# Neighbourhood attention values with the probabilities stationary, and outputs transposed back

## The chip, the cores and the metric

The kernel runs on one core of a Trainium2 chip. The metric is the device time of one execution in microseconds (us). The core has TensorE (PE; its weight loads are shown as an engine PEld of their own), VectorE (DVE), ScalarE (ACT), GpSimd (POOL) and SyncE (SP), which here issues most of the transfers.

## The reference

Two transformer blocks on 512 tokens of width 1024 follow one another. The change lies in the second, in its neighbourhood attention: 16 heads of width 64 on a grid of 8 rows by 64 columns, with a context of 256 further keys. With 8 rows the window covers all rows, and 16 columns around the query. What is computed for each head, cut to what matters:

```python
s_loc = einsum('bqhd,biqjhd->bhqij', q_row, k_win) * scale + bias      # 8 x 16 neighbours
s_ctx = einsum('bqhd,bkhd->bhqk', q_row, k_ctx) * scale                # 256 context keys
p = softmax(concatenate([s_loc, s_ctx], axis=-1))
out = einsum('bhqij,biqjhd->bqhd', p_loc, v_win) + einsum('bhqk,bkhd->bqhd', p_ctx, v_ctx)
```

The result goes through the output projection (w_o, 1024 x 1024) and on to the feed-forward layer.

## The kernel before, in words

All products are made of high and low parts in the type fp32r: a value x is split into high = round(x) and low = x - high, and a product is high x high + high x low + low x high, three matmuls into one PSUM bank (`product`, L1765 to L1769). In `matmul(out, stationary, moving)` the second operand is loaded as weights, and the third streams through.

The attention runs in NA_G = 64 steps g; head is g // 4, and tau = g % 4 is a strip of 128 query tokens (8 rows by 16 columns). A strip meets 512 keys: two chunks of 128 local keys and two of context. Each engine has its own loop over g, written out by hand, and semaphores join them:

- TensorE: `na_transpose(g)` (four transposes of the exponentials, 128 x 128 each, into a bank), `na_scores(g + 4)` (two matmuls of 512 columns), `na_values(g - 1)` (four key chunks by three matmuls, 64 columns stationary, 128 queries moving). A head's output is feature-major, 64 partitions by 512 queries, in bank 6 or 7 by the head's parity.
- VectorE: the reciprocal of a step's denominator (`na_den_step`), bias and maximum for g + 3 (`na_max`), low part of the transposed probabilities (L1718).
- ScalarE: the exponential for g + 2 (`na_exp`, which sums the denominator along), high part of the transposed probabilities (L1086), and every fourth step a copy of a finished head's output to `q_raw` (`na_raw`), from strips to token order.
- GpSimd: `normalise(g + 1)` multiplies the exponentials of one step with their reciprocals before they are transposed; for each pair of heads `output_high` and `output_low` split q_raw into q_hi and q_lo. The last pair is split by ScalarE and VectorE instead (`na_last_high`, `na_last_low`).
- SP: loads per head of queries (`qd`), masked bias (`bias`), and per pair of heads of values (`vt_h`, `vt_l`).

Around the loop stand the last units of the qkv projection (with the first three score steps in the last one) and the output projection `na_o`, four units of 48 matmuls, whose first unit takes k = 0 to 7 as the pairs' parts are ready (`arrive`). ScalarE and VectorE split each unit's weights one unit ahead (`split_w`, L636 and L1128), after the loop's own instructions in their order.

Of the kernel before, what the change touches and what calls it, by code (L numbers as in the profile page):

```python
# [115 lines left out]
def program(nc, t, consts, out):  # L116
# [4 lines left out]
    with ctx:  # L121
# [125 lines left out]
        na_den, na_rden = small[:, 176:180], small[:, 180:184]  # L247
# [23 lines left out]
        vt_h = [place("vt_h0", G + 20992, [P, 10, P], F32R)] + [place(f"vt_h{b + 1}", 16384 + 1280 * b, [P, 10, P], F32R) for b in range(2)]  # L271
        vt_l = [place("vt_l0", G + 22272, [P, 10, P], F32R)] + [place(f"vt_l{b + 1}", 18944 + 1280 * b, [P, 10, P], F32R) for b in range(2)]
# [32 lines left out]
        def sem(name):  # L305
# [16 lines left out]
        vt_ps, vt_hi, vt_lo, vm_hi_done = sem("vt_ps"), sem("vt_hi"), sem("vt_lo"), sem("vm_hi_done")  # L322
# [30 lines left out]
        ns_ps, ns_max, ns_exp, ns_rden, ns_norm = (sem(n) for n in ("ns_ps", "ns_max", "ns_exp", "ns_rden", "ns_norm"))  # L353
        np_ps, np_h, np_l, no_ps, no_out, no_hi, no_lo, no_last_lo = (sem(n) for n in (
            "np_ps", "np_h", "np_l", "no_ps", "no_out", "no_hi", "no_lo", "no_last_lo"))
# [101 lines left out]
        def _(sp):  # L457
# [168 lines left out]
        def _(act):  # L626
# [346 lines left out]
            def na_exp(g):  # L973
# [3 lines left out]
                if g >= 4:  # L977
                    act.wait_ge(np_ps, g - 3)
                act.activation(sc[:, tau, :], bank(score_bank(g)), ACT.Exp, bias=na_nmax[:, tau:tau + 1], scale=-1.0,
                               accum_out=na_den[:, tau:tau + 1]).then_inc(ns_exp, 1)  # L980

            def na_raw(head):
                a, half = divmod(head, 2)
                act.wait_ge(no_ps, head + 1)
                if head == 2:
                    act.wait_ge(v_spill_hi[3], V_SPILLED)
                if head == 8:
                    act.wait_ge(v_spill_lo[3], V_SPILLED)
                rows = slice(64 * half, 64 * half + 64)
                act.activation(q_raw[rows, a, :].rearrange("p (r t c) -> p t r c", t=4, c=16),  # L990
                               bank(6 + half)[0:64, :].rearrange("p (t r c) -> p t r c", t=4, r=8), ACT.Copy).then_inc(no_out, 1)

            def na_last_high(half):
                act.wait_ge(no_ps, NA_HEADS - 1 + half)
                rows, a = slice(64 * half, 64 * half + 64), KT - 1
                act.activation(q_hi[rows, a, :].rearrange("p (r t c) -> p t r c", t=4, c=16),
                               bank(6 + half)[0:64, :].rearrange("p (t r c) -> p t r c", t=4, r=8), ACT.Copy).then_inc(no_out, 1)
# [84 lines left out]
            for g in range(NA_G):  # L1082
# [4 lines left out]
                if g % 4 == 1 and g > 4:  # L1087
                    if g // 4 < NA_HEADS - 1:
                        na_raw(g // 4 - 1)
                    else:  # L1090
                        na_last_high(0)
            na_last_high(1)
# [29 lines left out]
        def _(dve):  # L1122
# [477 lines left out]
            def na_den_step(g):  # L1600
                dve.wait_ge(ns_exp, g + 1)
                v.reciprocal(na_rden[:, g % 4:g % 4 + 1], na_den[:, g % 4:g % 4 + 1]).then_inc(ns_rden, 1)  # L1602

            def na_last_low(half):
                dve.wait_ge(no_out, NA_HEADS - 1 + half)
                rows, a = slice(64 * half, 64 * half + 64), KT - 1
                v.tensor_tensor(q_lo[rows, a, :].rearrange("p (r t c) -> p t r c", t=4, c=16),
# [777 lines left out]
```

## Time and profile before

| | |
|---|---|
| Time, median of 3 runs | 1675.33 us (1674.86 to 1676.63) |
| Span of the profiled execution | 1676.0 us; the profile gives no further time around it |
| TensorE busy over the span | 1629.4 us (97%) |
| VectorE, ScalarE, GpSimd busy | 983.1, 773.7, 182.7 us |
| Attention loop, first to last transposes | 1129.9 to 1245.5 us from the span's start |

A row of the timeline or of the chain gives start, duration, engine, and line of the code. Matmuls are pipelined: the duration of one contains its way through the array, and the pace is read from start to start. When work before a matmul still runs, its recorded start can be early and its duration longer.

### The profile page before, as it was taken

The numbers are of one execution on the slowest core, as the hardware profiler recorded it, in microseconds if no ns is written. First come the engines' busy times: TensorE is split into PE (matmuls) and PEld (weight loads), VectorE is DVE, ScalarE is ACT, GpSimd is POOL, SyncE is SP. The second block draws the span as 40 slices with busy tenths as digits, with TensorE's granted clock in tenths as the row PEclk, the third lists the DMA queues.
The fourth block names the chain that finished last, engine by engine and source line by source line (L and its number), as shares of the span: only waits on it lengthen the run. The fifth ranks groups of instructions, "written<-read, shape, count | busy, mean of one in ns | idle before, by whom it ended". The sixth has DMA issues, their size and how long they took to land.

```text
span 1676.0 us, 22095 instructions
## 1 busy us (share of the span) xinstructions
PE 1629.4 (97%) x8707; PEld 1383.9 (83%) x8707; DVE 983.1 (59%) x1282; ACT 773.7 (46%) x1111; POOL 182.7 (11%) x226
## 2 busy tenths in 40 slices
PE   7999999999999999999999999999998999999998
PEld 7878888889898788888886888998887788888887
DVE  5465554566555567777777667537864555335543
ACT  5334433244444456666555388626862333223320
POOL 3770000000000000000000000105750000000000
PEclk9999999999999999999999999999999899999999
DMA  8652123323324244475653221478743233333332
GB/s 254 218 178 58 50 76 101 129 98 128 124 88 139 75 133 125 153 209 172 201 160 113 92 73 55 163 216 236 200 124 94 68 87 87 98 104 97 92 92 79
DMA packets 258374, 211.12 MB, mean 126 GB/s; under 512 B 7827, under 2 KB 241662, under 8 KB 258286
## 3 DMA queue, kind: packets, MB, share of 16 engines
q1 hardware_dynamic: 243646, 162.40, 33.2%
q0 software_dynamic: 11456, 42.72, 7.4%
q10 hardware_dynamic: 3184, 4.77, 0.9%
q8 instruction: 62, 1.02, 0.3%
q14 instruction: 26, 0.21, 0.0%
HBM read 190.25 MB, written 22.76 MB: 127 GB/s over the span
## 4 chain that ended last, share of the span: by engine, by line
PE 85%; DVE 6%; ACT 5%; POOL 1%; issue 1%; DMA 1%; ACTq 0%; POOLq 0%; DVEq 0%; SPq 0%
PE ps L1767 26%; PE ps L1769 26%; PE ps L1768 26%; DVE w_lo L1128 2%; ACT w_hi L636 2%; PE ps L2186 1%; PE ps L1914 1%; POOL sc L2334 1%; ACT mod_tmp L791 1%; PE ps L2178 1%; PE ps L2179 1%; POOL q_lo L2343 1%; PE ps L1900 0%; DMA cst<-in_consts 0%; DMA qd<-q_scr 0%
## 5 line engine op out<-in xcount | busy, mean ns | idle before, releaser
L1767 PE MATMUL ps<-h_hi,w_hi 128*128 128x512 f32 x960 | 377.0, 393 | 5.1 <-DVE w_lo L1128 2.6
L1768 PE MATMUL ps<-h_lo,w_hi 128*128 128x512 f32 x960 | 375.0, 391 | 0.0
L1769 PE MATMUL ps<-h_hi,w_lo 128*128 128x512 f32 x960 | 374.7, 390 | 0.0
L1128 DVE TENSOR_TENSOR w_lo<-w_raw,w_hi 128x2048 fp32r<-128x2048 f32 (+1 forms) x135 | 288.8, 2140 | 115.7 <-ACT w_hi L636 115.3
L636 ACT ACTIVATE w_hi<-w_raw 128x2048 fp32r<-128x2048 f32 (+1 forms) x135 | 240.4, 1781 | 98.4 <-PE ps L1769 94.2
L1767 PEld LDWEIGHTS ps<-h_hi,w_hi 128*128 128x128 f32 x960 | 180.9, 188 | 44.8 <-DVE w_lo L1128 4.1
L1769 PEld LDWEIGHTS ps<-h_hi,w_lo 128*128 128x128 f32 x960 | 180.9, 188 | 38.0
L1768 PEld LDWEIGHTS ps<-h_lo,w_hi 128*128 128x128 f32 x960 | 181.1, 189 | 36.3
L1767 PE MATMUL ps<-xg_hi,w_hi 128*128 128x512 f32 x352 | 138.2, 393 | 2.4 <-DVE w_lo L1128 2.4
L1769 PE MATMUL ps<-xg_hi,w_lo 128*128 128x512 f32 x352 | 137.8, 391 | 0.0
L1768 PE MATMUL ps<-xg_lo,w_hi 128*128 128x512 f32 x352 | 137.6, 391 | 0.0
L1768 PE MATMUL ps<-a_lo,w_hi 128*128 128x512 f32 x352 | 137.1, 389 | 0.0
L791 ACT ACTIVATE mod_tmp<-mod_raw,small 128x256 f32<-128x256 f32 x256 | 105.4, 496 | 0.0
L2322 POOL DMA_DIRECT2D mod_raw<-in_l_w_mod x24 | 21.2, 886 | 746.3 <-DVE h_lo L1137 405.1
L1767 PEld LDWEIGHTS ps<-xg_hi,w_hi 128*128 128x128 f32 x352 | 66.4, 189 | 15.8 <-DVE w_lo L1128 2.8
L1769 PEld LDWEIGHTS ps<-xg_hi,w_lo 128*128 128x128 f32 x352 | 66.5, 189 | 14.2
L1768 PEld LDWEIGHTS ps<-xg_lo,w_hi 128*128 128x128 f32 x352 | 66.5, 189 | 13.1
L1768 PEld LDWEIGHTS ps<-a_lo,w_hi 128*128 128x128 f32 x352 | 66.1, 188 | 13.1
L2334 POOL TENSOR_TENSOR sc<-sc,small 128x512 f32<-128x512 f32 x64 | 66.4, 1040 | 49.4 <-DVE small L1602 49.4
L1767 PE MATMUL ps<-a_hi,w_hi 128*128 128x512 f32 x176 | 69.4, 394 | 1.7 <-DVE w_lo L1128 1.3
L1767 PE MATMUL ps<-an_hi,w_hi 128*128 128x512 f32 x176 | 68.7, 390 | 0.9 <-DVE w_lo L1128 0.9
L1769 PE MATMUL ps<-a_hi,w_lo 128*128 128x512 f32 x176 | 68.7, 390 | 0.0
(356 smaller groups left out, 3105.9 us busy)
## 6 DMA issues: line engine op xcount, KB each, us to landing
mod_raw<-in_l_w_mod POOLq DMA_DIRECT2D x24, 1024.0 KB, 7.9
w_raw<-in_w_ffn_in SPq DMA_DIRECT2D x44, 512.0 KB, 5.0
w_raw<-in_l_ffn_w_up SPq DMA_DIRECT2D x44, 512.0 KB, 4.5
w_raw<-in_w_in SPq DMA_DIRECT2D x40, 512.0 KB, 5.0
w_raw<-in_l_na_w_qkv SPq DMA_DIRECT2D x24, 512.0 KB, 4.6
w_raw<-in_w_mem_kv SPq DMA_DIRECT2D x16, 512.0 KB, 4.0
masked_scr<-mb POOLq DMA_DIRECT2D x16, 384.0 KB, 2.7
w_raw<-in_w_ffn_out SPq DMA_DIRECT2D x16, 384.0 KB, 3.7
```

Source lines behind the costliest of these rows:

```text
L636: act.activation(whi[s][:, 0:size], raw[s][:, 0:size], ACT.Copy).then_inc(w_hi, 1)
L791: last = act.activation(mod_tmp[:, k, :], mod_raw[c % 2][:, k, :], ACT.Copy, scale=silu_c[:, 8 * vec + k:8 * vec + k + 1])
L1128: v.tensor_tensor(wlo[s][:, 0:size], raw[s][:, 0:size], whi[s][:, 0:size].bitcast(F32), ALU.subtract).then_inc(w_lo, 1)
L1767: mm(o, w_h, x_h, start=first, stop=False, **kw)
L1768: mm(o, w_h, x_l, start=False, stop=False, **kw)
L1769: return mm(o, w_l, x_h, start=False, stop=last, **kw)
L1914: last = mm(z[:, zat[n] + (j - n) * P:zat[n] + zlen[n]], w, s[:, zat[j]:zat[j] + zlen[j]], start=False, stop=j == TT - 1, skip_group_check ...
L2178: mm(o, qd[head % 2][:, 0, P * tau:P * tau + P], keys, start=True, stop=False)
L2179: mm(o, qd[head % 2][:, 1, P * tau:P * tau + P], keys, start=False, stop=True).then_inc(ns_ps, 1)
L2186: last = nc.tensor.transpose(bank(prob_bank(g))[:, c * P:c * P + P], sc[:, g % 4, c * P:c * P + P], ident)
L2322: pool.dma_start(mod_raw[c % 2][:, :, :], w_mod[:, :, 256 * c:256 * c + 256]).then_inc(table_in[c % 2], 16)
L2334: pool.tensor_tensor(sc[:, g % 4, :], sc[:, g % 4, :], na_rden[:, g % 4:g % 4 + 1].to_broadcast([P, 512]), ALU.mult).then_inc(ns_norm, 1)
```

## The change

The values are computed the other way round. The transposed probabilities of a chunk (128 keys by 128 queries) become the stationary operand, and the values move: high and low values lie side by side in one tile (`vt`, [128, 2, 10, 128]), so that one matmul with np_hi stationary makes high x high and high x low in two column groups of 64, and a second with np_lo stationary adds low x high to the first group. A head's output is now token-major: 128 queries by four strips by (two groups of 64 features).

- `na_raw` copies the head's whole bank to `o_raw` (ScalarE).
- `output_rows` (GpSimd) adds the two groups, and multiplies with the reciprocal of the denominator. The exponentials are no longer normalised, and `na_transpose` waits for the exponential itself.
- `na_factors` (VectorE) makes the four reciprocals of a head in one instruction; denominators have eight columns for four.
- `na_output` (TensorE) transposes a pair of heads back to feature-major, four transposes into bank 7, after `na_values(g - 1)` of the steps g = 11, 19, ...; the last pair inside the first unit of `na_o`, at k = 3. In steps whose head is odd, `na_values` waits until bank 7 is copied out.
- `na_out` (ScalarE) copies that bank to q_raw, for the last pair to q_hi; `output_high`, `output_low` and `na_last_low` remain, the last for 128 partitions at once.

The diff, cut to its core:

```diff
-        vt_h = [place("vt_h0", G + 20992, [P, 10, P], F32R)] + [place(f"vt_h{b + 1}", 16384 + 1280 * b, [P, 10, P], F32R) for b in range(2)]
-        vt_l = [place("vt_l0", G + 22272, [P, 10, P], F32R)] + [place(f"vt_l{b + 1}", 18944 + 1280 * b, [P, 10, P], F32R) for b in range(2)]
+        vt = [place(f"vt{b}", off, [P, 2, 10, P], F32R) for b, off in enumerate((G + 20992, 16384, 18944))]
+        o_raw = [place(f"o_raw{b}", 23552 + 512 * b, [P, TT, 2, NA_DIM]) for b in range(2)]
+        o_tok = [place(f"o_tok{b}", G + 3072 + 512 * b, [P, TT, 2, NA_DIM]) for b in range(2)]
...
             def load_values(a):
...
-                for x, dst in enumerate((vt_h[values_of(a)], vt_l[values_of(a)])):
+                for x in range(2):
+                    dst = vt[values_of(a)][:, x]
...
             def na_exp(g):
+                if g >= 8 and tau == 0:
+                    act.wait_ge(ns_rden, g // 4 - 1)
...
             def na_raw(head):
                 act.wait_ge(no_ps, head + 1)
+                if head >= 2:
+                    act.wait_ge(no_rows, 2 * head - 2)
+                act.activation(o_raw[head % 2][:, :, :, :].rearrange("p t x d -> p (t x d)"), bank(6 + head % 2), ACT.Copy
+                               ).then_inc(no_raw, 1)
+
+            def na_out(a):
+                act.wait_ge(no_T, a + 1)
...
+                to, of = (q_raw, q_hi)[a == KT - 1], bank(7).rearrange("p (t r c) -> p t r c", t=4, r=8)
+                act.activation(to[:, a, :].rearrange("p (r t c) -> p t r c", t=4, c=16), of, ACT.Copy).then_inc(no_out, 1)
...
                 if g % 4 == 1 and g > 4:
+                    na_raw(g // 4 - 1)
+                if g % 8 == 4 and g > 8:
+                    na_out(g // 8 - 1)
+            na_raw(NA_HEADS - 1)
+            na_out(KT - 1)
...
+            def na_factors(head):
+                dve.wait_ge(ns_exp, 4 * head + 4)
+                if head >= 2:
+                    dve.wait_ge(no_rows, 2 * head - 2)
+                x = slice(4 * (head % 2), 4 * (head % 2) + 4)
+                v.reciprocal(na_rden[:, x], na_den[:, x]).then_inc(ns_rden, 1)
...
             for g in range(NA_G):
-                if 1 < g + 1 < NA_G:
-                    na_den_step(g + 1)
...
+                if g % 4 == 2:
+                    na_factors(g // 4)
...
             def na_transpose(g):
-                pe.wait_ge(ns_norm, g + 1)
+                pe.wait_ge(ns_exp, g + 1)
...
+                    elif a:
+                        pe.wait_ge(no_out, a)
                     if head >= 2:
-                        pe.wait_ge(no_out, head - 1)
+                        pe.wait_ge(no_raw, head - 1)
+                o = bank(6 + head % 2)[:, tau * P:tau * P + P]
                 for c in range(4):
                     chunk = chunk_of[tau][c] if c < 2 else 2 + c
-                    last = product(bank(6 + head % 2)[0:64, tau * P:tau * P + P], vt_h[x][:, chunk, cols], vt_l[x][:, chunk, cols],
-                                   np_hi[:, g % 2, c * P:c * P + P], np_lo[:, g % 2, c * P:c * P + P], c == 0, c == 3)
+                    keys = slice(c * P, c * P + P)
+                    mm(o.rearrange("p (x d) -> p x d", x=2), np_hi[:, g % 2, keys], vt[x][:, :, chunk, cols], start=c == 0, stop=False)
+                    last = mm(o[:, 0:NA_DIM], np_lo[:, g % 2, keys], vt[x][:, 0, chunk, cols], start=False, stop=c == 3)
...
+            def na_output(a):
+
+                pe.wait_ge(no_rows, 4 * a + 4)
+                for n in range(TT):
+                    last = nc.tensor.transpose(bank(7)[:, n * P:n * P + P], o_tok[a % 2][:, n, :, :].rearrange("p x d -> p (x d)"), ident)
+                last.then_inc(no_T, 1)
...
+                if g % 8 == 3 and g > 8:
+                    na_output(g // 8 - 1)
...
+            def head_outputs(k):
+
+                if k == 3:
+                    na_output(KT - 1)
...
+            pair_layer("na_o", q_hi, q_lo, arrive=head_outputs)
...
-            def normalise(g):
-                pool.wait_ge(ns_rden, g + 1)
-                pool.tensor_tensor(sc[:, g % 4, :], sc[:, g % 4, :], na_rden[:, g % 4:g % 4 + 1].to_broadcast([P, 512]),
-                                   ALU.mult).then_inc(ns_norm, 1)
+            def output_rows(head):
+
+                a, half = divmod(head, 2)
+                raw_o = o_raw[half]
+                pool.wait_ge(no_raw, head + 1)
+                pool.tensor_tensor(raw_o[:, :, 0, :], raw_o[:, :, 0, :], raw_o[:, :, 1, :], ALU.add).then_inc(no_rows, 1)
+                pool.wait_ge(no_rows, 2 * head + 1)
+                pool.wait_ge(ns_rden, head + 1)
+                if a >= 2:
+                    pool.wait_ge(no_T, a - 1)
+                factor = na_rden[:, 4 * half:4 * half + 4].rearrange("p (t o) -> p t o", o=1).to_broadcast([P, TT, NA_DIM])
+                pool.tensor_tensor(o_tok[a % 2][:, :, half, :], raw_o[:, :, 0, :], factor, ALU.mult).then_inc(no_rows, 1)
...
+            for head in range(NA_HEADS):
+                output_rows(head)
+                if head % 2 == 0 and head:
+                    output_high(head // 2 - 1)
+                    output_low(head // 2 - 1)
```

## Rows read from the trace of the kernel before

**Rows 1.** Page, busy time of TensorE; windows, busy time in the loop.
```profile
PE 1629.4 (97%) x8707; PEld 1383.9 (83%) x8707; DVE 983.1 (59%) x1282; ACT 773.7 (46%) x1111; POOL 182.7 (11%) x226
...
1125.00:1250.00 125.00, 115.99 (x1197) 103.77 (x1196) 94.53 (x258) 93.19 (x210) 78.51 (x78) 0.99 0.67 185
```

**Rows 2.** Chain of waits in the loop: start, length, what.
```profile
1142.19 6.01 DMA qd<-q_scr
...
1156.20 0.67 PE ps L2186 x4
...
1184.10 0.67 PE ps L2186 x4
...
1187.30 1.25 POOL q_lo L2343
...
1189.61 0.66 PE ps L2186 x4
...
1239.96 0.67 PE ps L2186 x4
...
1245.45 0.67 PE ps L2186 x4
```

**Rows 3.** Timeline of one loop step, TensorE.
```profile
1180.61 0.62 PE L2186 MATMUL ps<-cst,sc 128*128 128x128 f32 x4
...
1181.53 0.22 PE L1767 MATMUL ps<-np_hi,vt_h 128*64 128x128 f32 x1
...
1182.19 0.22 PE L1769 MATMUL ps<-np_hi,vt_l 128*64 128x128 f32 x1
...
1182.25 0.62 PE L2186 MATMUL ps<-cst,sc 128*128 128x128 f32 x4
```

**Rows 4.** Timelines elsewhere: 128 stationary columns (shape behind the star), few moving.
```profile
88.81 0.27 PE L1901 MATMUL ps<-qk_lo,qk_hi 64*128 64x128 f32 x1
88.92 0.27 PE L1902 MATMUL ps<-qk_hi,qk_lo 64*128 64x128 f32 x1
...
943.25 0.97 PEld L2134 LDWEIGHTS ps<-cst,sqacc 128*128 128x128 f32 x8
```

**Rows 5.** Timeline of the loop, ScalarE and VectorE back to back.
```profile
1180.25 0.59 ACT L990 ACTIVATE q_raw<-ps 64x512 f32<-64x512 f32 x1
...
1180.86 0.69 ACT L979 ACTIVATE sc<-ps,small 128x512 f32<-128x512 f32 x1
...
1182.02 0.69 ACT L979 ACTIVATE sc<-ps,small 128x512 f32<-128x512 f32 x1
...
1182.77 0.15 DVE L1602 RECIPROCAL small<-small 128x1 f32<-128x1 f32 x1
...
1184.15 0.15 DVE L1602 RECIPROCAL small<-small 128x1 f32<-128x1 f32 x1
```

**Rows 6.** Page, groups of instructions: the normalisation on GpSimd.
```profile
L2334 POOL TENSOR_TENSOR sc<-sc,small 128x512 f32<-128x512 f32 x64 | 66.4, 1040 | 49.4 <-DVE small L1602 49.4
```

**Rows 7.** Windows at the loop's start: PE busy; PEclk, DMA share, GB/s end it.
```profile
1140.00:1150.00 10.00, 7.86 (x80) 6.96 (x79) 6.98 (x21) 6.40 (x16) 5.79 (x6) 0.91 1.02 297
1150.00:1160.00 10.00, 9.93 (x103) 9.11 (x102) 6.78 (x21) 7.25 (x16) 5.27 (x6) 0.92 1.03 274
...
1146.00:1147.00 1.00, 0.20 (x2) 1.00 0.96 341
```

**Rows 8.** Timeline from the last values into the output projection.
```profile
1247.53 0.27 PE L1767 MATMUL ps<-np_hi,vt_h 128*64 128x128 f32 x1 [0.70 <-DVE np_lo L1137]
...
1248.29 0.45 PE L1767 MATMUL ps<-q_hi,w_hi 128*128 128x512 f32 x1
1248.49 0.59 ACT L996 ACTIVATE q_hi<-ps 64x512 fp32r<-64x512 f32 x1 [1.75 <-PE ps L1769]
...
1252.35 2.29 DVE L1128 TENSOR_TENSOR w_lo<-w_raw,w_hi 128x2048 fp32r<-128x2048 f32 x1 [1.89 <-ACT w_hi L636]
...
1259.26 0.39 PE L1767 MATMUL ps<-q_hi,w_hi 128*128 128x512 f32 x1
```

More of the change, by code:

```diff
@@ L352, in program @@
         bias_in = [sem(f"bias_in{b}") for b in range(3)]
[L353 to L355 removed]
+        ns_ps, ns_max, ns_exp, ns_rden = (sem(n) for n in ("ns_ps", "ns_max", "ns_exp", "ns_rden"))
+        np_ps, np_h, np_l, no_ps, no_raw, no_rows = (sem(n) for n in (
+            "np_ps", "np_h", "np_l", "no_ps", "no_raw", "no_rows"))
+        no_T, no_out, no_hi, no_lo, no_last_lo = (sem(n) for n in ("no_T", "no_out", "no_hi", "no_lo", "no_last_lo"))
         gs_zero, gs_done, gc_step, gl_done, gf_done, ga_hi = (sem(n) for n in (
@@ L978, in na_exp @@
                     act.wait_ge(np_ps, g - 3)
+                if g >= 8 and tau == 0:
+                    act.wait_ge(ns_rden, g // 4 - 1)
                 act.activation(sc[:, tau, :], bank(score_bank(g)), ACT.Exp, bias=na_nmax[:, tau:tau + 1], scale=-1.0,
-                               accum_out=na_den[:, tau:tau + 1]).then_inc(ns_exp, 1)
+                               accum_out=na_den[:, g % 8:g % 8 + 1]).then_inc(ns_exp, 1)
             def na_raw(head):
-                a, half = divmod(head, 2)
                 act.wait_ge(no_ps, head + 1)
-                if head == 2:
+                if head >= 2:
[4 more added lines that the diff above has]
+                act.wait_ge(no_T, a + 1)
+                if a == 1:
                     act.wait_ge(v_spill_hi[3], V_SPILLED)
-                if head == 8:
+                if a == 4:
                     act.wait_ge(v_spill_lo[3], V_SPILLED)
[L989 to L997, printed above, removed]
+                to, of = (q_raw, q_hi)[a == KT - 1], bank(7).rearrange("p (t r c) -> p t r c", t=4, r=8)
+                act.activation(to[:, a, :].rearrange("p (r t c) -> p t r c", t=4, c=16), of, ACT.Copy).then_inc(no_out, 1)
             def head_squares(i, job):
@@ L1598, in _, with na_last_low @@
             norm_apply_shifted(3, gain1, 0, tb3)
[L1600 to L1607, printed above, removed]
-                                bank(6 + half)[0:64, :].rearrange("p (t r c) -> p t r c", t=4, r=8),
-                                q_hi[rows, a, :].bitcast(F32).rearrange("p (r t c) -> p t r c", t=4, c=16),
+            def na_factors(head):
[4 more added lines that the diff above has]
+                v.reciprocal(na_rden[:, x], na_den[:, x]).then_inc(ns_rden, 1)
+            def na_last_low():
+                dve.wait_ge(no_out, KT)
+                a = KT - 1
+                v.tensor_tensor(q_lo[:, a, :].rearrange("p (r t c) -> p t r c", t=4, c=16),
+                                bank(7).rearrange("p (t r c) -> p t r c", t=4, r=8),
+                                q_hi[:, a, :].bitcast(F32).rearrange("p (r t c) -> p t r c", t=4, c=16),
                                 ALU.subtract).then_inc(no_last_lo, 1)
@@ L2252, in _ @@
                     na_values(g - 1)
+                if g % 8 == 3 and g > 8:
+                    na_output(g // 8 - 1)
             na_values(NA_G - 1)
-            pair_layer("na_o", q_hi, q_lo, arrive=lambda k: pe.wait_ge(*((no_lo, k + 1) if k < KT - 1 else (no_last_lo, 2))))
+            def head_outputs(k):
+                if k == 3:
+                    na_output(KT - 1)
+                if k < KT - 1:
+                    pe.wait_ge(no_lo, k + 1)
+                else:
+                    pe.wait_ge(no_last_lo, 1)
+            pair_layer("na_o", q_hi, q_lo, arrive=head_outputs)
             norm_stats(4, 45)
@@ L2352, in _ @@
             pool.memset(bias[2][:, 3, :], 0.0).then_inc(mb_built, 1)
-            normalise(0)
-            normalise(1)
-            for g in range(NA_G):
-                if 1 < g + 1 < NA_G:
-                    normalise(g + 1)
-                a, step = divmod(g, 8)
-                if a and step == 3:
-                    output_high(a - 1)
-                if a and step == 5:
-                    output_low(a - 1)
+            for head in range(NA_HEADS):
[3 more added lines that the diff above has]
+                    output_low(head // 2 - 1)
 _OUT_SHAPE = (1, SEQ, D)
```

17 lines of the change are left out of this document (4 added, 13 removed).

## The prediction

> **What bounds the kernel now.** I read the page first, then the windows over the attention loop, the chain of waits there, the timeline of one loop step, and last the timelines of two other stretches for the price of a weight load. The page [rows 1] shows TensorE busy for 97% of the span, but its busy time is modelled, and says nothing of what paces it. In the loop (64 steps, one for each head and 128 query tokens) the three engines beside TensorE are all at two thirds to three quarters [rows 1].
>
> A step on TensorE, in the order of the code, is four transposes of step g, two score matmuls of g+4, twelve value matmuls of g-1. In [rows 3] the transposes start at 1180.61 and again at 1182.25: 1.64 us, with no wait. Of this the values take 1182.25 - 1181.53 = 0.72: eleven steps of 0.06 (1181.53 to 1182.19) and 0.06 to the next transpose. So a step of nothing but TensorE's own work is 1.64, and eight (two heads) are 13.12.
>
> The chain [rows 2] shows what is lost beside that. From 1156.20 to 1239.96 the same place recurs every eight steps, six times: 83.76/6 = 13.96 us. The missing 0.84 stands between 1184.10 and 1189.61: GpSimd makes the low part of a finished head pair (q_lo, 1.25 us), and the normalisation of the next scores comes behind it in GpSimd's order, so the transposes wait. Ahead of 1156 another limit shows: a 6.01 us query load that lands at 1148.2 [rows 2], with TensorE idle from about 1146.2. The mean granted clock of the two stretches around it is 0.91 and 0.92, which is 1.8 and 1.6 us at 1.2 GHz, the lower of its two levels [rows 7].
>
> **The change part by part.**
>
> *Value matmuls.* Twelve with a value tile stationary (64 columns) and 128 moving columns become eight with a probability tile stationary: four with 128 moving columns, four with 64. Moving columns halve, from 1536 to 768 a step. But each of the eight loads 128 stationary columns, and each load serves one matmul. [Rows 4] price that: score matmuls of the first attention with 128 stationary and 128 moving columns start at 88.81 and 88.92, 0.11 apart, although the present ones, with half the stationary columns and as many moving, start 0.06 apart. And eight loads whose matmuls move a single column take 0.97 together: less 0.19 for the last one's own length, 0.78/7 = 0.111. One or 128 moving columns, the pace is the load's. So the eight take 7 x 0.111 = 0.78, and the step to the next transpose lies between 0.06 as now and a full 0.11: 0.84 to 0.89, against 0.72. The transposes' own first step now starts recorded early by about 0.02, so I take 0.134 more for a step, from 0.12 to 0.15 by that last interval alone. Bounds from farther rows: 0.06 a matmul below (the present pace), 0.111 above.
>
> *Normalisation and reciprocals.* 64 normalisations of 1.04 [rows 6] leave GpSimd, and with them the hop from exponential to transpose; 64 reciprocals become 16. This gives back the wait of 0.84 in eight steps, whole: transposes then wait for an exponential issued two steps earlier.
>
> *Output transposes.* For each head pair four transposes of 128 x 128 after a value block, 32 in all. They load 128 columns each, so four steps of 0.11, 0.44 us a pair, on TensorE's path with nothing over them. Bounds: 0.36 (three steps only and 0.03) to 0.55.
>
> *ScalarE.* The copy of a head's output stays (128 partitions for 64, 512 columns as before; 0.61 from start to start [rows 5]), and a copy of the transposed pair is added, about 0.6. Back to back a step costs ScalarE 1182.02 - 1180.86 = 1.16. Eight steps are 9.3, and three copies 1.8: 11.1 of some 14.6. Two copies meet in neighbouring steps: the work is 2 x 1.16 + 2 x 0.61 = 3.54 against 2 x 1.77, so the high parts come late by a quarter of a us, and the values, which start about 2.7 after their transposes where 2.08 is needed (below), have 0.6 to spare. Hidden.
>
> *VectorE.* 1184.15 - 1182.77 = 1.38 a step [rows 5], less most of a reciprocal. Hidden.
>
> *GpSimd.* Two operations of 256 elements a partition for each head. No such row exists; half of 1.04 is 0.52, and 1.29 (low part of 512 with an output rounded, as 1.25 in [rows 2]) is the ceiling. By either, a head takes 1.0 to 2.6, and the pair's high and low parts 1.9. A high part ends about 1.3 after its transposes (2.08, below, less VectorE's 0.75), a copy behind it at 1.9; the output transposes come two steps later, after a value block, at about 5.3. That leaves 3.4 us. Hidden by either end; queued behind these rows are only the next pair's high and low parts, which the output projection needs many us later.
>
> *Queues.* No transfer is added; the values land in one tile for two, in four transfers as before. SP's order is the same, its waits are on scores and values, which come later than now, so loads have more room, not less.
>
> *The opening.* Its first steps run up to the query load that ends near 1148.2, which SP had issued behind a queue of transfers that the change leaves alone. TensorE idles there 2 us; some 0.5 of the lengthening vanishes in it. Behind it, up to 1156.20: one value block at half clock (+0.3), three at full (+0.4), one output (+0.44), one GpSimd wait gone (-0.25): +0.9.
>
> *The steady part.* Eight steps: 13.12 + 8 x 0.134 + 0.44 = 14.63, against 13.96. Six times 0.67 = +4.0. Ends: 13.12 + 0.96 + 0.36 gives +2.9, 13.12 + 1.2 + 0.55 gives +5.5.
>
> *The close.* From the 61st transposes (1239.96) to the first projection matmul (1248.29, [rows 8]) 8.33 pass; no scores are left to cover, and the last steps wait on GpSimd. From transposes to their values the route over ScalarE and VectorE is 1247.53 - 1245.45 = 2.08 [rows 2, 8]. With that and 0.87 a value block, the fourth block ends 7.3 after the 61st transposes: -1.0.
>
> *The last pair.* Its output transposes stand inside the projection's first unit, at its fourth k: +0.45. Their inputs are ready about 2.2 after the last values, and TensorE comes there at 3 x 6 x 0.227 = 4.1. But ScalarE then copies only at about 4.8 to 5.4, and the split of the next weights comes behind this copy. Now it takes 5.56 from the copy's end (1248.49 + 0.59) to the low weights' end (1252.35 + 2.29) [rows 8], so it would end near 10.9 in the unit, which lasts 1259.26 - 1248.29 = 10.97 and 0.45 more. Hidden, with 0.4 left; without this cover it would cost what is over.
>
> Sum: 0.9 + 4.0 - 1.0 + 0.45 = +4.3 us. The profiled execution's span is 1676.0, so 1680.3 for it; it stands 0.7 above the median of 1675.3, so 1679.6 for the median. Step by step: values cost 64 x 0.134 = 8.6, outputs 3.6, and GpSimd's waits, the shorter close and the cover in the opening give back nearly 8.
>
> **The rivals.** A change of 0.2%, 3.35 us, is about what measurement can tell here.
>
> *The loads hide* (faster). If a load of 128 columns overlapped an earlier matmul better than in [rows 4], the eight matmuls would run nearer to the present 0.06. At 0.06 the block is 0.48, 0.24 less than now: eight steps are 13.12 - 1.92 + 0.44 = 11.64, just over ScalarE's 11.1 and VectorE's 11. That is -2.3 for eight steps, -14 in the steady part, and about -17 with the rest: 1658. It decides from about 0.09 a matmul: there the block is back at 0.72, and the steady part gains 6 x 0.4 = 2.4, so the total is near zero or below. For it: loads have an engine row of their own and overlap. Against it: both stretches of [rows 4] overlap in the same way, and pace at 0.11. Chance 0.09.
> The Trainium skill, page "TensorE: Matmul & The Clock Gate", section "Back-to-back issue gap", gives about 81 ns for a sustained pair of load and matmul with 128 moving columns; by that figure alone the block would be some 0.65 and the total an estimated -6 us. The rows of this case at 128 columns show 111 ns, and the rows decide.
>
> *The half clock goes* (no change). TensorE's idle stretch ahead of 1148.2 shrinks from 2 to about 1.5 us; the clock fell to 1.2 GHz around it for 3.4 us in all [rows 7]. If it does not fall, half of that, 1.7, and the 0.3 of the dearer block are saved: +2.3, 1677.6, within 0.2%. Together with errors of the sum toward its low end this is 0.24.
>
> *A wait in the new ring* (slower than forecast). Output transposes stand in TensorE's order ahead of the next step's; if the copy, sum and factor took over 3.4 us past the copy, they would hold scores and values behind them. At 1 us late for seven pairs: +7, 1686.6. Nothing in the rows of GpSimd speaks for it; the same place gives a late weight split in the projection. Chance 0.1.
>
> *Clock in the loop* (much slower). Should the granted clock fall to 1.2 GHz in the loop itself, a step is near 3.5 and the total over 1750. The single-column stretch of [rows 4] shows no such fall, but it is short. Chance 0.02.
>
> **How the numbers follow.** The forecast itself, slower by 3.4 to 6: 0.55. Slower in all: 0.55 + 0.1 + 0.02 = 0.67; within 0.2%: 0.24; faster: 0.09. The range leaves out the fully hidden loads and the clock in the loop: from 1674 (loads at 0.095, no half clock) to 1686 (the ring's waits).
>
> **What would show it.** Right: value matmuls with probability tiles stationary start 0.11 apart for 128 and 64 moving columns alike; no wait of the transposes on GpSimd; about 14.6 us from one pair to the next; GpSimd under half its busy time. Wrong: these matmuls start 0.06 to 0.09 apart, or transposes wait on ScalarE, or output transposes on GpSimd.

## The result and the profile after

The changed kernel takes 1680.52 us (median of 9 runs, 1677.96 to 1770.64) against 1675.79 for the kernel before in the same comparison: a ratio of 1.0029, interval 1.0019 to 1.0040. It is slower by 0.3%, 4.7 us, where 4.3 were forecast. Two runs at 1748.35 and 1770.64, with a mean granted clock of 0.95 and 0.94, are left out of the ratio, as are runs at such a clock in the experiments' ratios; experiments 6 and 12 show such runs from inside.

The profiled execution took 1685.71, with a span of 1684.0 at a mean granted clock of 0.991 (the granted clock is the share of full speed at which TensorE ran); it is the longest of the seven that are left, and the half clock in the rows below is part of that. The spans of the other runs follow their mean granted clock: 1676.3 at 0.996, 1677.2 at 0.995, 1678.8 at 0.994, 1681.6 at 0.992. That mean is taken over the whole execution and does not say where the clock was low.

The page, busy time of each engine (compare [rows 1]):

```profile
PE 1641.8 (97%) x8483; PEld 1401.6 (83%) x8483; DVE 979.5 (58%) x1233; ACT 776.9 (46%) x1119; POOL 142.7 (8%) x194
```

TensorE has 224 instructions fewer and is busy 12.4 us longer; GpSimd lost 40 us of work. The windows of the loop's opening (window, length, busy time and count of PE, PEld, DVE, ACT and POOL, granted clock, DMA share, GB/s), for [rows 7]:

```profile
1147.00:1148.00 1.00, 0.16 (x1) 0.19 (x2) 0.69 (x1) 0.87 (x3) 0.00 (x0) 1.00 1.07 376
1149.00:1150.00 1.00, 1.00 (x6) 1.00 (x7) 0.34 (x2) 0.00 (x0) 0.00 (x0) 0.50 1.06 367
1150.00:1160.00 10.00, 10.00 (x44) 9.42 (x43) 4.14 (x10) 4.29 (x10) 1.34 (x2) 0.50 0.89 229
1160.00:1170.00 10.00, 10.00 (x73) 9.46 (x71) 5.76 (x14) 6.94 (x16) 3.19 (x4) 0.88 0.32 94
1170.00:1180.00 10.00, 10.00 (x83) 9.57 (x83) 7.58 (x18) 8.04 (x20) 1.81 (x3) 1.00 0.94 249
```

After an idle stretch near 1147 the clock falls to 0.50, the 1.2 GHz level, and stays there from 1148.7 to 1162.3: 13.65 us, where [rows 7] add up to 3.4. Note that PE reads 10.00 of 10.00 busy at 0.50 as it does at 1.00; only the count of instructions (44 against 83) and the clock tell the two apart.

The chain of waits, for [rows 2] (L2189 is `na_transpose`, L2217 `na_output`, L1001 `na_out`'s copy):

```profile
1140.67 7.04 DMA qd<-q_scr
...
1175.65 0.49 PE ps L2217 x4
...
1177.85 0.49 PE ps L2189 x4
1179.61 0.49 PE ps L2189 x4
...
1248.48 0.49 PE ps L2217 x4
...
1249.94 0.59 ACT q_raw L1001
```

In the loop the chain now names TensorE alone. A step is 1179.61 - 1177.85 = 1.76 (1.767 over six steps, from 1177.68 to 1188.28 in the timeline), and a pair of heads (1248.48 - 1175.65)/5 = 14.57. GpSimd is gone from it. The copy of the last but one pair appears at the close.

The thirteenth transposes, which end the opening, and one step's timeline, for [rows 3]:

```profile
1160.55 1.06 PE L2189 MATMUL ps<-cst,sc 128*128 128x128 f32 x4
...
1184.75 0.65 PE L2189 MATMUL ps<-cst,sc 128*128 128x128 f32 x4
...
1185.84 0.31 PE L2208 MATMUL ps<-vt,np_hi 128*128 128x128 f32 x1
1185.99 0.25 PE L2209 MATMUL ps<-vt,np_lo 128*128 128x64 f32 x1
1186.07 0.31 PE L2208 MATMUL ps<-vt,np_hi 128*128 128x128 f32 x1
1186.21 0.25 PE L2209 MATMUL ps<-vt,np_lo 128*128 128x64 f32 x1
1186.29 0.31 PE L2208 MATMUL ps<-vt,np_hi 128*128 128x128 f32 x1
...
1186.51 0.66 PE L2189 MATMUL ps<-cst,sc 128*128 128x128 f32 x4
```

The pair of a high and a low product comes again every 0.22 or 0.23 (1185.84, 1186.07, 1186.29), so 0.11 for each load of 128 stationary columns, though one moves 128 columns and the other 64.

GpSimd's new operations, by groups of the loop, in place of [rows 6] (busy time and mean ns of one, then idle time before):

```profile
L2361 POOL TENSOR_TENSOR o_raw<-o_raw 128x256 f32<-128x256 f32 x16 | 11.7, 733 | 105.0 <-ACT o_raw L991 105.0
L2367 POOL TENSOR_TENSOR o_tok<-o_raw,small 128x256 f32<-128x256 f32 x16 | 9.8, 615 | 1.3
```

And the timeline from the last values into the projection, for [rows 8]:

```profile
1248.81 0.60 PE L2189 MATMUL ps<-cst,sc 128*128 128x128 f32 x4
...
1256.28 0.24 PE L2209 MATMUL ps<-vt,np_lo 128*128 128x64 f32 x1
1256.36 0.47 PE L1770 MATMUL ps<-q_hi,w_hi 128*128 128x512 f32 x1
...
1265.07 2.29 DVE L1132 TENSOR_TENSOR w_lo<-w_raw,w_hi 128x2048 fp32r<-128x2048 f32 x1 [2.00 <-ACT w_hi L639]
...
1267.86 0.39 PE L1770 MATMUL ps<-q_hi,w_hi 128*128 128x512 f32 x1
```

Where the span's 8.0 us came from, by these rows: up to the 13th transposes (1156.20 before, 1160.55 now) 4.35; the half clock's rest, up to 1162.3, 0.86; six pairs of heads 6 x (14.57 - 13.96) = 3.6; the close (1256.36 - 1248.81 = 7.55 for 8.33) -0.78; the projection (1300.28 - 1256.36 = 43.92 from its first to its last matmul, for 1291.67 - 1248.29 = 43.38) +0.54. That is 8.6 at the projection's end; what follows, which the change leaves alone, took 0.6 less. The first transposes start at 1129.74 for 1129.89, so the stretch ahead of the loop adds nothing here.

### The profile page after: what moved, and what is told of

The parts are those of the page before. It is cut to its first block, busy times and chain, and to the rows that moved or that the text cites. A ratio compares the mean times of both kernels' runs of the same rounds, so it can differ in the third digit from the quotient of the medians.

```text
span 1684.0 us, 21618 instructions
## 1 busy us (share of the span) xinstructions
PE 1641.8 (97%) x8483; PEld 1401.6 (83%) x8483; DVE 979.5 (58%) x1233; ACT 776.9 (46%) x1119; POOL 142.7 (8%) x194
## 4 chain that ended last, share of the span: by engine, by line
PE 86%; DVE 6%; ACT 5%; issue 1%; DMA 1%; SPq 0%; ACTq 0%; DVEq 0%
PE ps L1770 25%; PE ps L1772 25%; PE ps L1771 25%; DVE w_lo L1132 2%; ACT w_hi L639 2%; PE ps L2208 2%; PE ps L2189 2%; PE ps L2209 1%; PE ps L1917 1%; PE ps L2181 1%; PE ps L2182 1%; ACT mod_tmp L794 1%; DMA qd<-q_scr 0%; PE ps L1903 0%; DMA cst<-in_consts 0%
## 5 line engine op out<-in xcount | busy, mean ns | idle before, releaser
L1772 PE MATMUL ps<-an_hi,w_lo 128*128 128x512 f32 x176 | 68.5, 389 | 0.0
```

Source lines behind the costliest of these rows:

```text
L1772: return mm(o, w_l, x_h, start=False, stop=last, **kw)
```

## The experiments

The theory behind the forecast: each load of 128 stationary columns costs 0.11 whatever it serves; the freed GpSimd gives back 0.84 in eight steps, output transposes take 0.44, and the opening's gap sets how long the half clock lasts. The rivals: the moving columns cost something too, GpSimd gave back another amount, the new ring makes waits, or the clock falls in the loop itself. Each time below is a median with its extremes and number of runs; the ratio is against the kernel before in the same comparison.

**1. Work for the gap near 1147** (`e_fill`). Eight matmuls, whose result is overwritten, ahead of the ninth step's scores:

```diff
+                if g == 8:
+                    for n in range(8):
+                        mm(bank(score_bank(12)), kst[:, 0:P], kst[:, 0:512], start=True, stop=True)
```

> The changed kernel with eight extra matmuls of 512 columns into a free score bank, ahead of the score step that waits for the third head's queries; they keep TensorE busy in the gap of the opening and their result is overwritten. Theory 1 (the granted clock falls because of that gap, and the changed loop, once at 1.2 GHz, is slow to leave it): no half clock between 1145 and 1250 us, all runs between 1676.5 and 1679.5, so +1 to +4 us over before, and the spread of the changed kernel's runs gone. Rival (the loop's thinner work lets the clock fall by itself): stretches of half clock in the loop stay, and runs still reach 1683 and more.

1686.13 (1678.48 to 2046.07, 12 runs), ratio 1.0051 (1.0028 to 1.0075). The run at 2046.07 has a mean granted clock of 0.749; no trace of it is kept, and it stays unexplained. The windows of the profile:

```profile
1132.00:1134.00 2.00, 0.07 (x2) 0.05 (x1) 1.70 (x2) 1.13 (x2) 0.00 (x0) 1.00 0.00 0
...
1136.00:1162.00 26.00, 26.00 (x106) 23.97 (x106) 11.01 (x27) 10.85 (x27) 1.33 (x2) 0.50 0.78 216
1163.00:1170.00 7.00, 7.00 (x60) 6.74 (x59) 4.89 (x12) 4.28 (x10) 1.34 (x2) 1.00 0.47 119
```

Here the clock had fallen before the fill was reached, at 1135.2, behind an earlier idle stretch (1132 to 1134, between the first transposes and the fourth scores), and it came back at 1162.5. The fill itself ran at 1.2 GHz, so this run does not test the gap near 1147. The theory named the wrong gap, or only one of two; experiments 8, 10 and 12 part these.

**2. Moving columns doubled** (`e_wide`). The low product moves 128 columns instead of 64; its extra half, low x low, is added to the second column group:

```diff
-                    last = mm(o[:, 0:NA_DIM], np_lo[:, g % 2, keys], vt[x][:, 0, chunk, cols], start=False, stop=c == 3)
+                    last = mm(o.rearrange("p (x d) -> p x d", x=2), np_lo[:, g % 2, keys], vt[x][:, :, chunk, cols], start=False, stop=c == 3)
```

> The changed kernel with its second value matmul widened from 64 to 128 moving columns (it adds the low by low product too, which the reference's precision does not need). Theory (the load of 128 stationary columns sets the pace): the block of eight stays at 0.85 to 0.90 us, a loop step at full clock stays at 1.766, the time is the changed kernel's within its scatter. Rival (moving columns, or the narrow output, set part of the pace): four times 0.027 more a step, 1.87 us, and some 6.8 us in all.

1680.09 (1675.28 to 1683.7, 10 runs), ratio 1.0014 (1.0000 to 1.0029). Eight steps take 14.53. Its timeline:

```profile
1192.06 0.27 PE L2209 MATMUL ps<-vt,np_lo 128*128 128x128 f32 x1
1192.17 0.27 PE L2208 MATMUL ps<-vt,np_hi 128*128 128x128 f32 x1
```

Again 0.11 apart. A third more moving columns in the block are free: the load sets the pace. The Trainium skill, page "TensorE: Matmul & The Clock Gate", section "LDWEIGHTS (loading the stationary operand)", has a load's time in ns go with the stationary columns, their number over 1.2, by which an estimate for 128 is 107 ns; the 0.11 of these rows and of [rows 4] agrees.

This profile also shows the changed loop without a half clock. From its first to its 61st transposes:

```profile
1133.80:1247.44 113.64, 109.41 (x865) 103.29 (x863) 84.97 (x198) 86.66 (x201) 29.85 (x40) 1.00 0.68 185
```

That is 113.64 us, for 1239.96 - 1129.89 = 110.07 in the kernel before and 1248.81 - 1129.74 = 119.07 in the changed kernel's profile. The mean clock of the whole execution, 0.993, still lies in the middle of the changed kernel's runs (0.991 to 0.996), and the loop starts 4 us later.

**3. The normalisation alone left out of the kernel before** (`e_nonorm`). Its outputs are not divided by the denominators; the transposes wait for the exponential.

```diff
-                pe.wait_ge(ns_norm, g + 1)
+                pe.wait_ge(ns_exp, g + 1)
...
-                    normalise(g + 1)
```

> The kernel before without the normalisation on GpSimd (left out of the computation; the reciprocals stay), transposes waiting for the exponential itself as in the change: one part of the change alone. Theory: it gives back the 0.84 us a head pair and 1.0 at the close: eight steps take 13.1 to 13.2 us in place of 13.96, and the time falls by 6 to 7 us to about 1669. Rival (the wait is taken over by another engine, ScalarE's copies or VectorE): 13.6 or more for eight steps, and less than 3 us gained.

1669.66 (8 runs), ratio 0.9955 (0.9940 to 0.9971), 6.9 us less. Its chain:

```profile
1170.05 0.46 PE ps L2186 x4
...
1196.18 0.46 PE ps L2186 x4
```

(1196.18 - 1170.05)/2 = 13.07 from pair to pair, 0.89 under [rows 2], where the forecast's sum had 13.12 for a loop of TensorE's own work. This is what freeing GpSimd is worth here, with nothing put in its place.

**4. The wait shortened in the kernel before** (`e_split`). The low part of a finished pair is made in two halves, at steps 5 and 7, so that a normalisation comes between them:

```diff
+                x = slice(256 * half, 256 * half + 256)
+                r = pool.tensor_tensor(q_lo[:, a, x], q_raw[:, a, x], q_hi[:, a, x].bitcast(F32), ALU.subtract)
...
-                if a and step == 5:
-                    output_low(a - 1)
+                if a and step in (5, 7):
+                    output_low(a - 1, step // 7)
```

> The kernel before with GpSimd's low part of a finished pair cut in two halves of 256 columns, in the steps 5 and 7 of eight in place of one in step 5. Theory (the 1.25 us of this low part stand in the way of the next normalisation): 0.57 to 0.84 of the 13.96 us of eight steps go, so 3.5 to 6 us, about 1670 to 1672. Rival (the hop from reciprocal to normalisation is too long by itself, or two halves stall it twice): 13.9 us or more for eight steps, no change.

1673.95 (1671.35 to 1677.26, 12 runs), ratio 0.9981 (0.9969 to 0.9993). The chain and GpSimd's group:

```profile
1170.93 0.66 PE ps L2186 x4
...
1193.89 0.59 ACT q_raw L990
...
1196.65 1.05 POOL sc L2334
...
1197.75 0.66 PE ps L2186 x4
```
```profile
L2344 POOL TENSOR_TENSOR q_lo<-q_raw,q_hi 128x256 fp32r<-128x256 f32 x14 | 10.3, 737 | 0.0
```

(1197.75 - 1170.93)/2 = 13.41 from pair to pair, so 0.55 of the 0.84 is won without touching the values, just under the 0.57 expected. The rest is another wait, which the forecast had not told apart: ahead of the transposes at 1197.75 the chain names ScalarE's copy of a head's output and then, by way of an exponential, a reciprocal and other work of VectorE and ScalarE, the normalisation. The low part is not in it. The total, 1670 to 1672 by the expectation, was missed: near 1163 the seventeenth transposes are followed by the next only 3.6 us later, since TensorE, now earlier, waits for queries that come no sooner (two such waits in the loop, 2.9 us together).

**5. Four of the eight loads left out** (`e_nolow`). The changed kernel without the products of the low probabilities:

```diff
-                    mm(o.rearrange("p (x d) -> p x d", x=2), np_hi[:, g % 2, keys], vt[x][:, :, chunk, cols], start=c == 0, stop=False)
-                    last = mm(o[:, 0:NA_DIM], np_lo[:, g % 2, keys], vt[x][:, 0, chunk, cols], start=False, stop=c == 3)
+                    last = mm(o.rearrange("p (x d) -> p x d", x=2), np_hi[:, g % 2, keys], vt[x][:, :, chunk, cols], start=c == 0, stop=c == 3)
```

> The changed kernel with the four value matmuls of the low probabilities left out (low by high is missing from the result; the low parts are still made and waited for). Half the loads, two thirds of the moving columns. Theory (0.111 a load): a step of TensorE's own falls by 0.44 from 1.766 to 1.32, below ScalarE's 1.39, so eight steps end between 11.1 and 11.9 us in place of 14.57, and the time near 1655 to 1660. Rival (moving columns set the pace): 4 x 0.027 a step less, eight steps 13.7, time near 1674.

1666.26 (4 runs), ratio 0.9935 (0.9917 to 0.9952). Eight steps are 11.88 from one pair's output transposes to the next, and 12.66 in one pair that also waits for queries, which makes 12.03 on average. Its chain, and its waits in the loop (who waits, for whom: us, times, longest):

```profile
1193.19 0.46 PE ps L2216 x4
...
1205.07 0.46 PE ps L2216 x4
```
```profile
PEld ps L2208 <- DVE np_lo L1141: 12.8, 30, 1.0
...
PE ps L2181 <- DMA qd<-q_scr: 4.9, 3, 3.4
```

With TensorE at about 1.5 a step, the route from transposes over ScalarE and VectorE back to the values shows for the first time. Eight steps have 32 loads less, 3.5 us at 0.11; 14.57 - 11.88 = 2.69 came off, and by the first of these waits the rest went into that route. The loop was at the upper end of what was expected; the total misses its expectation by some 6 us, in which the waits for queries have a part.

**6. One output transpose for four** (`e_out1`). The other three quarters of each pair's outputs are left out.

```diff
-                for n in range(TT):
+                for n in range(1):
```

> The changed kernel with one output transpose a head pair in place of four (three quarters of the outputs are not transposed back; all waits and copies stay). Theory: 0.33 us less for eight steps at full clock, 14.24 in place of 14.57, so 2.6 us in all. Rival (the transposes lie in a wait, or cost more through the waits around them than their own pace): 14.57 unchanged, or below 14.0.

1772.47 (runs 1772.36, 1773.05, 1680.69, 1772.58). The windows of its profile, whose span is 1770.6:

```profile
1130.00:1132.00 2.00, 0.21 (x1) 0.21 (x2) 1.53 (x2) 0.97 (x2) 0.00 (x0) 1.00 0.00 0
1132.00:1134.00 2.00, 2.00 (x10) 1.68 (x10) 1.45 (x4) 0.65 (x2) 0.00 (x0) 0.73 0.10 6
...
1150.00:1250.00 100.00, 100.00 (x423) 94.19 (x422) 41.20 (x98) 42.88 (x100) 14.93 (x20) 0.50 0.39 106
...
1345.00:1350.00 5.00, 5.00 (x24) 4.08 (x23) 1.18 (x2) 2.23 (x3) 0.00 (x0) 1.00 0.00 0
```

Behind the first gap the clock falls at 1132.9 and stays at 0.50 for 211.6 us, through the whole loop and up to the projection: a step is 3.33. This is the rival that the prediction called the clock in the loop, down to its "near 3.5, over 1750". The run says nothing of the transposes' own price; experiment 9 does.

**7. The kernel before, split and its loads reordered** (`e_best`). Experiment 4's edit, and SP takes two groups of transfers later:

```diff
             load_queries(2)
             load_bias(2)
-            load_values(1)
...
                 if head == 1:
+                    load_values(1)
                     spill_values(sp, 3, 0)
+                if head == 3:
                     spill_values(sp, 3, 1)
```

> The kernel before with GpSimd's low part cut in two, and the opening's transfers in another order on SP: the second pair's values behind the queries and bias that are due sooner, and the last spill of low values two heads later. Theory: TensorE's waits for queries near 1148 and 1165 us and the half clock behind them go, 3 to 4 us beside the 3.5 of the split: eight steps 13.4, time 1668 to 1671. Rival (the values of the second pair then come late instead, or the queries still wait for other transfers): no more than the split alone, 1673 to 1674.

1672.03 (1670.5 to 1676.86, 9 runs), ratio 0.9981 (0.9968 to 0.9994). The wait near 1148 is gone, and pairs are 13.40 apart. The clock held in the loop, but it did so in experiment 4's profile with the wait in place. One step, from 1158.94 to 1162.18, still takes 3.24 for 1.64, at the scores that need the sixth head's queries, so the order of the loads gave next to nothing beyond experiment 4, and the 1668 to 1671 expected were missed.

**8. Both gaps closed in the changed kernel** (`e_gapless`). Experiment 7's order, and nine matmuls, overwritten later, in the first gap:

```diff
                 if g == 0:
+                    for n_ in range(9):
+                        mm(bank(6), kst[:, 0:P], kst[:, 0:512], start=True, stop=True)
                     pe.wait_ge(evac, b + n)
```

> The changed kernel with the opening's transfers in the same new order, and nine extra matmuls of 512 columns (overwritten later) in TensorE's first gap of the opening, ahead of score step 3; the gap near 1147 should go by the transfers. Theory (the half clock of the changed loop begins at a gap of the opening and then stays): no half clock from 1130 to 1250, eight steps 14.57 throughout, runs within 1674 to 1679 and no run above. Rival (the thinner loop loses the clock by itself): half clock appears within the loop, runs to 1683 and more as for the changed kernel.

1678.81 (1677.51 to 1681.17, 12 runs), ratio 1.0013 (1.0002 to 1.0024). Windows:

```profile
1132.00:1134.00 2.00, 2.00 (x11) 1.49 (x9) 1.79 (x2) 1.26 (x2) 0.00 (x0) 1.00 0.00 0
...
1160.00:1240.00 80.00, 79.83 (x635) 75.84 (x635) 60.39 (x143) 63.24 (x149) 25.58 (x35) 1.00 0.66 184
```

The first gap is filled, the clock holds in the loop, eight steps are 14.57, and all runs lie within 3.7 us, though up to 2.2 above the 1674 to 1679 expected. With the half clock of the opening away, the change still costs. How much it costs by itself is not measured by this ratio: the kernel before was not run with the same two edits, and from its first to its thirteenth transposes it takes 26.31 where this run takes 23.73.

**9. Experiments 6 and 8 together** (`e_out1_gapless`).

```diff
-                for n in range(TT):
+                for n in range(1):
...
+                    for n_ in range(9):
+                        mm(bank(6), kst[:, 0:P], kst[:, 0:512], start=True, stop=True)
...
-            load_values(1)
...
+                    load_values(1)
```

> The changed kernel with one output transpose a pair in place of four (three quarters of the outputs are not transposed back), now with the opening of the gapless experiment: new order of transfers, and nine overwritten matmuls in the first gap. Theory 1 (the half clock through the whole loop began at that gap, and thin work then kept it): full clock in the loop, eight steps 14.24 us, 2.6 us under the gapless kernel, so near 1676. Rival (this loop loses the clock by itself): half clock in the loop, times near 1770 again.

1677.39 (1675.16 to 1680.67, 10 runs), ratio 1.0000 (0.9990 to 1.0009). Its chain:

```profile
1170.01 0.44 PE ps L2190 x4
...
1198.58 0.44 PE ps L2190 x4
```

Eight steps are (1198.58 - 1170.01)/2 = 14.285, so three transposes cost 0.28, 0.093 each, where 0.33 was expected. The total is 1.4 under experiment 8's by the medians, 2.2 by the two ratios, where 2.6 were expected: 0.28 for six pairs is 1.7. The clock held here too (1.00 from 1130 to 1240), in the loop that ran at half clock in experiment 6.

**10. Only the first gap closed** (`e_firstgap`): the nine matmuls of experiment 8 without the order of the loads.

```diff
                 if g == 0:
+                    for n_ in range(9):
+                        mm(bank(6), kst[:, 0:P], kst[:, 0:512], start=True, stop=True)
```

> The changed kernel with the nine overwritten matmuls in TensorE's first gap of the opening alone; transfers as in the changed kernel. Theory (the lasting half clock begins at the first gap): no run over 1690, most between 1677 and 1682; the second gap, near 1147, may still bring a half clock of a few us. Rival (the second gap does it, or the transfers' order was what helped): runs to 1685 and far above stay, as in the changed kernel.

1682.56 (1678.09 to 1772.05, 12 runs, three of them at 1715.72, 1770.1 and 1772.05), ratio 1.0024 (1.0012 to 1.0036). In the profile that was taken the clock held (1.00 from 1130 to 1240), and from the first transposes to the thirteenth it took 25.15 us against 26.31 in the kernel before. The expectation, no run over 1690, failed. That the gap near 1147 started the fall in the three far runs is argued from their mean clocks (0.973, 0.94 and 0.939); no trace of them is kept. In the changed kernel's own profile the fall does stand behind that gap.

**11. The best of the kernel before** (`e_best2`): experiment 7 with the last low spill two heads later still, at head 5.

```diff
                 if head == 1:
+                    load_values(1)
                     spill_values(sp, 3, 0)
+                if head == 5:
                     spill_values(sp, 3, 1)
```

> The kernel of the split low part and the new order of the opening's transfers, with the last spill of low values two heads later still (head 5). Theory (the queries of the sixth head landed late behind that spill and the third pair's values): TensorE's wait of 1.4 us near 1160 goes, eight steps 13.4, time 1670 to 1671. Rival (the values alone keep the queries late): the wait stays, 1672 as before this step.

1671.98 (1671.38 to 1675.5, 6 runs), ratio 0.9971 (0.9959 to 0.9983): faster than both kernels, and by 5.5 us than the kernel before (1677.43 in this comparison). TensorE's wait for queries, by its waits, is down to one of 0.8:

```profile
PE ps L2179 <- DMA qd<-q_scr: 0.8, 1, 0.8
```

The median is experiment 7's, as the rival had it; the shorter wait did not show in the total.

**12. Only the second gap closed** (`e_order`): the order of the loads without the nine matmuls.

```diff
-            load_values(1)
...
                 if head == 1:
+                    load_values(1)
                     spill_values(sp, 3, 0)
+                if head == 3:
                     spill_values(sp, 3, 1)
```

> The changed kernel with the new order of the opening's transfers alone, no extra matmuls: the first gap of TensorE stays, the second (near 1147) goes. Theory A (either gap can start the lasting half clock): some runs at 1685 and above, up to 1770, remain. Theory B (the second gap alone starts it): all runs within 1676 to 1682, as with both gaps closed.

1682.98 (1677.32 to 1782.16, 14 runs, six of them from 1752 up), ratio 1.0020 (1.0010 to 1.0031). The windows of its profile:

```profile
1132.00:1134.00 2.00, 1.07 (x10) 0.83 (x8) 1.80 (x2) 1.33 (x2) 0.00 (x0) 1.00 0.00 0
1134.00:1140.00 6.00, 4.99 (x23) 4.52 (x24) 4.27 (x9) 2.17 (x6) 0.00 (x0) 0.69 0.42 107
1140.00:1240.00 100.00, 100.00 (x423) 94.19 (x422) 39.95 (x96) 42.36 (x99) 14.92 (x20) 0.50 0.44 124
...
1314.00:1316.00 2.00, 2.00 (x18) 1.91 (x18) 0.85 (x2) 1.49 (x3) 0.32 (x1) 1.00 0.04 8
```

From 1136.3 the clock stays at 0.50 for 177.5 us, behind the first gap. So the first gap alone can start a long fall, and by experiment 10 the second probably can. With both closed none of the 22 runs of experiments 8 and 9 is over 1681.17, where with one closed 9 of 26 are over 1700. Open gaps do not bring it every time: the ten runs of experiment 2, with both open, end at 1683.7.

## Why the prediction was right, point by point

| step of the prediction | forecast | measured | by |
|---|---|---|---|
| value block, per step | +0.134 | 1.767 - 1.64 = +0.127 | chain |
| wait on GpSimd, per eight steps | -0.84 | gone; -0.89 with the normalisation left out of the kernel before | chain, experiment 3 |
| output transposes, per pair | +0.44 | 14.57 - 8 x 1.767 = +0.43, of which three of the four are 0.28 | chain, experiment 9 |
| eight steps | 14.63 | 14.57 | chain |
| steady part | +4.0 | +3.6 | chain |
| close | -1.0 | -0.78 | timeline |
| last pair | +0.45 | +0.54 | timeline |
| opening | +0.9 | +4.35, and 0.86 behind it | windows |
| GpSimd's new operations | 0.52 to 1.29 | 0.733 and 0.615 | groups |

*The loads.* They pace the values at 0.11, with 128 or 64 columns moving, as [rows 4] had it, and doubling the smaller of the two changed nothing (experiment 2). The rival in which the loads hide is refuted.

*GpSimd.* What it gives back was sized within 0.05 for eight steps. With experiment 3 the loop's account closes: 13.96 less 0.89 is 13.07; eight steps of 1.767 are 14.14, so 1.07 goes to the values; the outputs' 0.43 makes 14.57. The new way of the values costs more than the wait that it removes. The size was right, but the place was not: the forecast put the whole 0.84 between 1184.10 and 1189.61, behind the low part. By its own rows those three steps take 5.51, 0.59 more than 3 x 1.64, and the step ahead of them, from 1182.25 [rows 3] to 1184.10, takes 1.85, another 0.21. Splitting the low part won 0.55 and left the second wait (experiment 4); the change removes both, since both come by way of the normalisation, which is no longer there. In the loop GpSimd is busy for 29.95 of 125 us (1125 to 1250) for the 78.51 of [rows 1], under half, as forecast.

*The ring.* No transpose in the loop waits on GpSimd, none of `na_output` either. The split of the projection's second weights ended at 1265.07 + 2.29 = 1267.36, 0.5 ahead of its unit's end at 1267.86; 0.4 was forecast. The close gave back 0.2 less than forecast: in the chain ScalarE's copy of the seventh pair, at 1249.94, now stands ahead of the last exponentials and high parts, which the forecast's route of 2.08 had not counted. That this copy makes the whole difference was not tried.

*The opening* is the term that was mis-sized. Of its work, little of the 0.9 is left when the clock is set aside: 13.65 us of half clock for 3.4 make 10.25/2 = 5.1 of the 4.35 + 0.86 = 5.2 measured. The prediction held the half clock at its length before, or gone; in the profiled execution it grew fourfold, and in the profiles of experiments 2 and 10 there is none in the loop's first 100 us. How long it lasted in the other runs of the changed kernel no trace shows. So the match of 4.7 with 4.3 is partly luck: the steady part, close and projection give 3.4 at the projection's end, and the opening then gives anything from about nothing to 5.2. Experiment 2's loop, at full clock, is 3.6 longer than the kernel before's up to the 61st transposes, where the opening and the steady part were to add 4.9. With both gaps closed, experiment 8 stands 0.13%, 2.2 us, above the kernel before, which keeps its own idle stretch and 3.4 us at half clock.

*The clock in the loop* had a chance of 0.02, and 2 of 9 runs of the changed kernel have the times and mean clocks that experiments 6 and 12 show from inside; no trace of these two is kept. The size was right. What the prediction held against it, the short stretch of single-column matmuls in [rows 4] at full clock, does not hold in every trace: in nine of the fourteen kept, the granted clock falls between 940 and 960. In the changed kernel's own the same matmuls run from 939.9 to 942.5, and the clock falls 1.4 us behind them for 3.4 us, with TensorE recorded as busy all the while:

```profile
941.00:944.00 3.00, 3.00 (x27) 3.00 (x27) 0.35 (x2) 0.53 (x2) 0.00 (x0) 0.98 0.93 312
944.00:947.00 3.00, 3.00 (x16) 3.00 (x16) 0.00 (x0) 0.00 (x0) 0.00 (x0) 0.50 0.12 38
```

So the clock can also fall without an idle stretch just ahead of it, and the piece of evidence could have spoken the other way.

*Open.* Why a fall ends after 13.65 us in one execution and after 211.6 in another of nearly the same code is not settled, nor why it comes at all in some executions only: the first gap, of some 2 us, left the clock at 1.00 in the profiles of both kernels and of experiments 2 to 5. Nor is it settled why the kernel before, which idles in the same two places, shows no long half clock in any run here. Its value blocks have twelve matmuls for eight; no run set that apart from the rest.

## What to carry to other kernels

Count the stationary columns, not the moving ones, when each load serves one matmul: halving the moving columns bought nothing here, and twice the stationary ones cost 0.05 a matmul. Price what a freed engine gives back by leaving its work out, and look for the cheapest way to the same wait: a low part in two halves won 0.55 of 0.84, where moving the whole normalisation cost more than it won. Where such a loop stands behind idle stretches of TensorE (two of some 2 us here), try to close them, and read the granted clock beside the busy share.

## What was not expected of the hardware

An idle stretch of some 2 us on TensorE was followed by 13.65, 27.3, 177.5 or 211.6 us at 1.2 GHz, with TensorE recorded as busy for all of it: the clock stayed down through a loop whose loads set the pace, and a step then took 3.33 for 1.77. With nine overwritten matmuls in one gap and two groups of transfers taken later for the other, it stayed at 1.00 in the profiles of experiments 8 and 9. In other profiles the same stretches were followed by no fall, and near 944 the clock fell with no idle stretch just ahead.

A split operation on GpSimd is not half as long: 256 elements a partition take 0.737 where 512 take 1.25, so the halves together cost 0.22 more, and still won because of what stood behind them.
